# Expert pass of a mixture of experts: combination and first turn between the two up products, second turn inside the gathering, and a last pass of its own

**Profiler page.** One profiled execution on the slowest core, in us unless ns is written; L12 is line 12 of the kernel. 1 busy time (PEld: TensorE's weight loads), 2 busy tenths in 40 slices (PEclk: granted clock), 3 DMA queues, 4 the chain that ended last, 5 costly groups with the idle time before them and its releaser, 6 DMA issues.

```text
span 1930.2 us, 29833 instructions
## 1 busy us (share of the span) xinstructions
PE 1823.0 (94%) x12120; PEld 1248.1 (65%) x12120; DVE 745.5 (39%) x1574; ACT 615.4 (32%) x1095; POOL 85.7 (4%) x104
## 2 busy tenths in 40 slices
PE   5999999999999999998999999999999999999997
PEld 4855899999899998868444445444444444444446
DVE  2575677556577645375112112122121121221216
ACT  3456555444455535374111111011011111110115
POOL 0010111000111101001000000000000000000002
PEclk8999999999999999898999999999999999999998
DMA  9638555564465554206999999999999999999991
GB/s 393 250 157 342 224 178 188 183 235 168 179 225 178 194 181 165 88 1 243 375 424 426 425 425 427 425 427 426 425 428 426 426 427 426 426 427 425 427 424 46
DMA packets 64941, 592.80 MB, mean 307 GB/s; under 512 B 6000, under 2 KB 9328, under 8 KB 10448
## 3 DMA queue, kind: packets, MB, share of 16 engines
q1 hardware_dynamic: 64416, 589.75, 75.2%
q10 hardware_dynamic: 432, 1.71, 0.2%
HBM read 590.39 MB, written 1.05 MB: 306 GB/s over the span
## 4 chain that ended last, share of the span: by engine, by line
PE 52%; DMA 28%; DVE 10%; ACT 7%; issue 2%; SPq 1%; ACTq 0%; POOL 0%; DVEq 0%
DMA ring<-in_experts 27%; PE ps L2367 15%; DVE wd_lo L1179 6%; ACT wd_hi L718 4%; PE ps L2377 3%; PE ps L1856 3%; PE ps L1852 3%; PE ps L1853 3%; PE ps L2354 2%; PE ps L2132 2%; PE ps L2127 2%; PE ps L2128 2%; PE ps L1906 2%; PE ps L1870 1%; PE ps L1871 1%
## 5 line engine op out<-in xcount | busy, mean ns | idle before, releaser
L2367 PE MATMUL ps<-ring,A 128*64 128x512 f32 x2112 | 468.6, 597 | 38.8 <-ACT A L1061 22.8
L2367 PEld LDWEIGHTS ps<-ring,A 128*64 128x64 f32 x2112 | 169.0, 137 | 333.6 <-issue 332.8
L1715 DVE TENSOR_TENSOR A<-ps,W 128x512 f32<-128x512 f32 x66 | 45.4, 688 | 788.8 <-PE ps L2404 788.8
L1179 DVE TENSOR_TENSOR wd_lo<-ring,wd_hi 128x2048 fp32r<-128x2048 f32 x107 | 244.7, 2290 | 185.4 <-ACT wd_hi L718 185.4
L1852 PE MATMUL ps<-aL_hi,wd_hi 128*128 128x256 f32 x1040 | 256.8, 285 | 3.7 <-ACT wd_hi L718 2.0
L1853 PE MATMUL ps<-aL_lo,wd_hi 128*128 128x256 f32 x1040 | 254.9, 283 | 0.0
L718 ACT ACTIVATE wd_hi<-ring 128x2048 fp32r<-128x2048 f32 x107 | 203.8, 1905 | 118.2 <-PE ps L2132 69.8
L2377 PE MATMUL ps<-ring,A 128*64 128x512 f32 x1056 | 233.9, 595 | 0.0
L1852 PEld LDWEIGHTS ps<-aL_hi,wd_hi 128*128 128x128 f32 x1040 | 199.3, 192 | 6.5 <-issue 5.2
L1853 PEld LDWEIGHTS ps<-aL_lo,wd_hi 128*128 128x128 f32 x1040 | 199.5, 192 | 0.1
L1050 ACT ACTIVATE A<-ps 128x512 f32<-128x512 f32 x66 | 39.4, 597 | 472.6 <-PE ps L2367 472.6
(11 more groups left out here) (365 smaller groups left out, 2178.9 us busy)
## 6 DMA issues: line engine op xcount, KB each, us to landing
ring<-in_experts SPq DMA_DIRECT2D x198, 2048.0 KB, 17.2
ring<-in_weights SPq DMA_DIRECT2D x161, 1024.0 KB, 5.0
hT<-in_x SPq DMA_DIRECT2D x1, 1024.0 KB, 7.6
hT<-in_ctx SPq DMA_DIRECT2D x1, 1024.0 KB, 15.0
hT<-in_weights SPq DMA_DIRECT2D x1, 1024.0 KB, 5.9
tab<-in_tables ACTq DMA_DIRECT2D x1, 768.0 KB, 10.5
out<-aT SPq DMA_DIRECT2D x2, 384.0 KB, 2.5
A<-in_tables SPq DMA_DIRECT2D x1, 548.0 KB, 6.4
```

The source lines that it names most:

```text
L1179: dve.tensor_tensor(wd_lo[:, b], cell(PLAN[name]["first"][k]["cell"]), wd_hi[:, b].bitcast(F32), ALU.subtract).then_inc(split_lo, 1)
L1715: dve.tensor_tensor(m_gl[:, j].rearrange("p c h n -> p (c h) n"), ps[:, 6 + j, :].rearrange("p (c n) -> p c n", c=8), b_up[:, bass.ds(e * ...
L2367: mm = pe.matmul(ps[h * CAP:(h + 1) * CAP, 4 + j, :], xg[:, c, :], w[:, c, h], start=(c == 0), stop=(c == KC - 1))
```

**Starting point.**

| | before |
|---|---|
| median of 3 runs | 1932.92 us |
| the profiled execution's own time | 1932.22 us |
| its span in the profile | 1930.2 us |
| PE (TensorE matmul) busy | 1823.0 us, 94% |
| VectorE / ScalarE busy | 745.5 us / 615.4 us |
| up product, line L2367, 2112 matmuls | 468.6 us |
| down product, line L2377, 1056 matmuls | 233.9 us |
| gathering, line L2354, 1088 matmuls | 128.6 us |
| combination, line L2388, 528 matmuls | 65.9 us |

**Computes.**

```python
D_MODEL, N_EXPERTS, TOP_K = 1024, 32, 4
D_FF_2, SWIGLU_LIMIT, SWIGLU_ALPHA = D_MODEL, 7.0, 1.702

def moe(x, w_router, b_router, w_up, b_up, w_down, b_down):
    ...
    logits = (xf @ w_router + b_router).astype(jnp.float32)
    top_v, top_i = lax.top_k(logits, TOP_K)
    w = jax.nn.softmax(top_v, axis=-1)
    ...
    h = lax.ragged_dot(xs, w_up, sizes) + b_up[sorted_e]
    g, lin = jnp.split(h, 2, axis=-1)
    g = jnp.minimum(g, SWIGLU_LIMIT)
    lin = jnp.clip(lin, -SWIGLU_LIMIT, SWIGLU_LIMIT)
    act = g * jax.nn.sigmoid(SWIGLU_ALPHA * g) * (lin + 1.0)
    y = lax.ragged_dot(act, w_down, sizes) + b_down[sorted_e]
    y = y * w.reshape(-1)[order][:, None].astype(y.dtype)
    return jax.ops.segment_sum(y, tok, num_segments=n).reshape(B, T, D)

# in the second block
h = h + moe(rmsnorm(h, ln2[i]), w_router[i], b_router[i], w_up[i], b_up[i], w_down[i], b_down[i])
h = h + (p[i] @ w_ple[i]) * jax.nn.sigmoid(rmsnorm(h, ln_ple[i]) @ w_ple_gate[i])
```

**Modification.** On TensorE a pass is now: first up product, combination, turn of the first half of `u`, second up product, turn of the weighted one-hots, two chunks of the gathering, turn of the second half, the other six chunks, down product. The two turns write banks 6 and 4 (before 6 and 7), the gathering bank 7 (before 5), the down product bank 5 (before 4). The wait for `y` stands only in front of the combination. The turn of the routing weights moves behind the first up product of pass 0. The last pass gets a body of its own, which gathers nothing. ScalarE's order follows; in the last pass it rounds gate cell 0 ahead of the `y` copy and cell 1 behind it, and VectorE splits cell 1 behind the residual.

```diff
--- before.py
+++ after.py
@@ -47,6 +47,7 @@
 NE, TOP_K = 32, 4
 CAP = 64
 SPILL = 1
+TURN_BANKS, GATHER_BANK, DOWN_BANK = (6, 4), 7, 5
 PASSES = NE + SPILL
 LATER = (T - CAP) // CAP
 LIMIT, ALPHA = 7.0, 1.702
@@ -471,7 +472,7 @@
         turned_out, turned_ready = sem("turned_out"), sem("turned_ready")
 
 
-        MOE_SEMS = dict(oh=(1, 1, 0), ohw=(0, 1, 0), gather=(1, 1, 0), xg=(1, 1, 0), fed=(0, MCELLS, 0), u=(0, 2, 0),
+        MOE_SEMS = dict(oh=(1, 1, 0), ohw=(0, 1, 0), gather=(0, 1, 0), xg=(0, 1, 0), fed=(0, MCELLS, 0), u=(0, 2, 0),
                         turn=(0, 2, 0), glu=(0, 8, 0), sig=(0, 2, 0), act=(0, 2, 0), oht=(1, 1, 0), ohT=(1, 1, 0),
                         y=(1, 1, 0), comb=(0, 1, 0))
         moe = {k: sem("moe_" + k) for k in MOE_SEMS}
@@ -608,7 +609,8 @@
                         sp.wait_ge(moe["fed"], since(more, "fed") + p * MCELLS + pair_fed(m) - MCELLS)
                         load_pair(m, e)
 
-                sp.wait_ge(split_lo, split_count("gate", 1))
+                sp.wait_ge(split_lo, split_count("gate", 0))
+                sp.wait_ge(split_hi, split_count("gate", 1))
                 for k in range(2, 4):
                     sp.wait_ge(landed[k], PLAN["gate"]["first"][k]["landed"])
                 passes(sp, more, again)
@@ -1042,34 +1044,43 @@
             def experts(M):
                 def copy_xg(p):
                     act.wait_ge(moe["gather"], since(M, "gather") + p + 1)
-                    act.activation(xg, ps[:, 5, :].rearrange("p (c n) -> p c n", c=KC), ACT.Copy).then_inc(moe["xg"], 1)
-
-                def one(p, e, tile=None, last=False):
-                    for j in range(2):
-                        act.wait_ge(moe["fed"], since(M, "fed") + p * MCELLS + 4 * j + 4)
-                        act.activation(u[:, j, :], ps[:, 4 + j, :], ACT.Copy).then_inc(moe["u"], 1)
-                    for j in range(2):
-                        act.wait_ge(moe["glu"], since(M, "glu") + p * 8 + 4 * j + 3)
-                        act.activation(m_sig[:, j], m_gl[:, j, :, 0, :], ACT.Sigmoid, scale=ALPHA).then_inc(moe["sig"], 1)
-                    copy_xg(p + 1)
+                    act.activation(xg, ps[:, GATHER_BANK, :].rearrange("p (c n) -> p c n", c=KC), ACT.Copy).then_inc(moe["xg"], 1)
+
+                def copy_u(p, j):
+                    act.wait_ge(moe["fed"], since(M, "fed") + p * MCELLS + 4 * j + 4)
+                    act.activation(u[:, j, :], ps[:, 4 + j, :], ACT.Copy).then_inc(moe["u"], 1)
+
+                def sigmoid(p, j):
+                    act.wait_ge(moe["glu"], since(M, "glu") + p * 8 + 4 * j + 3)
+                    act.activation(m_sig[:, j], m_gl[:, j, :, 0, :], ACT.Sigmoid, scale=ALPHA).then_inc(moe["sig"], 1)
+
+                def one(p, e, first=False, tile=None, last=False):
+                    copy_u(p, 0)
+                    if first:
+                        weights_turned()
+                    sigmoid(p, 0)
+                    copy_u(p, 1)
                     act.wait_ge(moe["oht"], since(M, "oht") + p + 2)
                     act.activation(ohT, ps[:, 6, 0:T], ACT.Copy).then_inc(moe["ohT"], 1)
+                    sigmoid(p, 1)
                     if last:
-                        for k in range(2):
-                            gate_round(k, split_hi)
+                        gate_round(0, split_hi)
+                    else:
+                        copy_xg(p + 1)
                     act.wait_ge(moe["fed"], since(M, "fed") + (p + 1) * MCELLS)
-                    act.activation(y, ps[:, 4, :], ACT.Copy).then_inc(moe["y"], 1)
+                    act.activation(y, ps[:, DOWN_BANK, :], ACT.Copy).then_inc(moe["y"], 1)
+                    if last:
+                        gate_round(1, split_hi)
                     if tile is not None:
                         act.wait_ge(pp_out, tile + 1)
-                        act.activation(oT2[:, tile, :], ps[:, 7, 0:T], ACT.Copy).then_inc(x_gained, 1)
+                        act.activation(oT2[:, tile, :], ps[:, 6, T:TT], ACT.Copy).then_inc(x_gained, 1)
 
                 copy_xg(0)
-                if M == main:
-                    weights_turned()
                 bring_in(ACT.Sigmoid, 2 + M)
                 if M == main:
-                    for p in range(TURNED):
-                        one(p, p, p - 1 if p else None)
+                    one(0, 0, True)
+                    for p in range(1, TURNED):
+                        one(p, p, tile=p - 1)
                     with act.Fori(TURNED, PASSES - 1) as p:
                         one(p, p)
                     one(PASSES - 1, PASSES - 1, last=True)
@@ -1712,7 +1723,7 @@
                         at = since(M, "glu") + p * 8 + 4 * j
                         g, l = m_gl[:, j, :, 0, :], m_gl[:, j, :, 1, :]
                         dve.wait_ge(moe["turn"], since(M, "turn") + p * 2 + j + 1)
-                        dve.tensor_tensor(m_gl[:, j].rearrange("p c h n -> p (c h) n"), ps[:, 6 + j, :].rearrange("p (c n) -> p c n", c=8),
+                        dve.tensor_tensor(m_gl[:, j].rearrange("p c h n -> p (c h) n"), ps[:, TURN_BANKS[j], :].rearrange("p (c n) -> p c n", c=8),
                                           b_up[:, bass.ds(e * 16 + 8 * j, 8)].unsqueeze(2).broadcast_to([P, 8, CAP]),
                                           ALU.add).then_inc(moe["glu"], 1)
                         dve.wait_ge(moe["glu"], at + 1)
@@ -1737,9 +1748,8 @@
                 dve.wait_ge(moe["comb"], PASSES)
                 experts(more)
                 dve.wait_ge(moe["comb"], since(more, "comb") + NE * LATER + 1)
-                for k in range(2):
-                    dve.wait_ge(again_hi, k + 1)
-                    gate_split(k, again_lo)
+                dve.wait_ge(again_hi, 1)
+                gate_split(0, again_lo)
 
             def gate_split(k, signal):
                 dve.tensor_tensor(g_lo[:, k], cell(k), g_hi[:, k].bitcast(F32), ALU.subtract).then_inc(signal, 1)
@@ -1758,7 +1768,7 @@
                         dve.wait_ge(norm_hi, x["split0"] + n)
                         dve.scalar_tensor_tensor(out=aL_lo[:, c, :], in0=hT[:, c, 0:T], scalar=vec("ln_ple", c, c + 1),
                                                  in1=aL_hi[:, c, :].bitcast(F32), op0=ALU.mult, op1=ALU.subtract).then_inc(norm_lo, 1)
-                for k in range(2, 4):
+                for k in range(1, 4):
                     dve.wait_ge(split_hi, split_count("gate", k))
                     gate_split(k, split_lo)
                 dve.wait_ge(norm_root, 7)
@@ -1828,9 +1838,8 @@
             plain_residual(w_out_done, lambda n: ps[:, n, 0:T])
             n_route = route()
             experts(main, n_route)
-            for k in range(2):
-                dve.wait_ge(split_hi, split_count("gate", k))
-                gate_split(k, split_lo)
+            dve.wait_ge(split_hi, split_count("gate", 0))
+            gate_split(0, split_lo)
             if_more(dve, more_experts)
             ple()
 
@@ -2347,15 +2356,23 @@
             def experts(M):
                 landings = 16 * PASSES * M
 
-                def gather(first=False):
-
-                    for c in range(KC):
+                def gather(chunks, first=False):
+
+                    for c in chunks:
                         for s in range(2):
-                            mm = pe.matmul(ps[:, 5, c * CAP:(c + 1) * CAP], xt[:, s, c * P:(c + 1) * P], oh[:, s, :],
+                            mm = pe.matmul(ps[:, GATHER_BANK, c * CAP:(c + 1) * CAP], xt[:, s, c * P:(c + 1) * P], oh[:, s, :],
                                            start=(s == 0), stop=(s == 1))
                             if first and c == 0 and s == 0:
                                 mm.then_inc(moe["oht"], 1)
-                    mm.then_inc(moe["gather"], 1)
+                    if c == KC - 1:
+                        mm.then_inc(moe["gather"], 1)
+
+                def turn(j, p):
+
+                    pe.wait_ge(moe["u"], since(M, "u") + p * 2 + j + 1)
+                    for c in range(4):
+                        mm = pe.transpose(ps[:, TURN_BANKS[j], c * P:(c + 1) * P], u[:, j, c * P:(c + 1) * P], ident)
+                    mm.then_inc(moe["turn"], 1)
 
                 def up(j, p):
 
@@ -2374,7 +2391,7 @@
                     pe.wait_ge(pair_landed[4 + kh], landings + 16 * p + 16)
                     for c in range(4):
                         for h in range(2):
-                            mm = pe.matmul(ps[h * CAP:(h + 1) * CAP, 4, :], m_act[:, 4 * kh + c, :], w[:, c, h],
+                            mm = pe.matmul(ps[h * CAP:(h + 1) * CAP, DOWN_BANK, :], m_act[:, 4 * kh + c, :], w[:, c, h],
                                            start=(kh == 0 and c == 0), stop=(kh == 1 and c == 3))
                     mm.then_inc(moe["fed"], 2)
 
@@ -2391,53 +2408,58 @@
                                 mm.then_inc(half_sum, 1)
                     mm.then_inc(moe["comb"], 1)
 
```

(39 more changed lines are left out.)

**Estimate beforehand.** The prediction took the weight stream (426 GB/s) to bound the steady passes, so only the end gains: 5.2 us, of which ScalarE gives 1.9 back. Sum: 1932.9 - 3.3 + 0.8 (clock) = 1930.4 us, range 1926 to 1935.

**After the run.** New time over old: 0.9976, so close to no change.

The kernel after the change takes 1927.1 us (median of 11 runs, 1925.37 to 1929.68); the kernel before takes 1931.68 us beside it (median of 11). The ratio is 0.9976, 95% interval 0.9968 to 0.9984, so 4.6 us are gone. In the two profiled executions the span went from 1930.2 to 1925.2 us.

The account below looks back on a forecast made before the run.

Parts of the forecast that it names:

- The steady passes bring nothing: Steady passes: the weight stream takes 29.5 us a pass against about 28.5 us of TensorE work, so 32 passes gain nothing.
- The down product ends 5.2 us earlier: End of the last pass: about 8.5 instead of 13.7 us remain from second up product to end of down product.
- The sum: Whole kernel: 1932.9 us less 3.3 us for earlier gate products plus 0.8 us for the clock, giving 1930.4 us.
- ScalarE gives 1.9 us back: Last pass: gate cell 1 is rounded after the y copy, ahead of cell 2 and the first aL_hi, costing 1.9 us.
- The wait ahead of the gate products grows to 4 us, with a longer half-clock stretch: Ahead of the gate products: wait from 2.65 to about 4 us; granted clock at 0.50, earlier seen for 3.2 or 12 us.
- the 0.8 us taken off for the clock: Gate products: average allowance of 0.8 us off the gain for the clock standing at 0.50 after the longer wait.
- Within 0.3%: Whole kernel: time within 0.3% of the kernel before, chance 0.71; faster by over 0.3% had 0.20, slower 0.09.

**Why the prediction came out right, and where it missed.**

**The main cause.** The gain is made in the last pass, on TensorE, after the last up weights have landed. From the start of the second up product to the end of the down product the kernel took 20.80 us before and takes 15.46 us after. With the last pass and the gate order alone changed, and the other 32 passes as they were, it took 15.46 us too, and the time was 0.9980 of the kernel before, where the whole change has 0.9976. Two things make up the 5.34 us. With the new order but the superfluous gathering put back it took 18.38 us, and the time was 0.9992 of the kernel before, so the order gives 2.42 us and leaving out the gathering then 2.92 us.

**The steady passes bring nothing: right.** The argument was that the weights come at 426 GB/s, about 29.5 us for a pass, and TensorE needs less. After the change the stream still moves 426 GB/s. From the issue of the first pair of pass 1 to the second up product of the last pass went 940.54 us before and 940.33 us after. Between 930 and 1860 us TensorE no longer waits for the `y` copy (22.8 us before) and waits for weights instead (32.0 us, before 14.4).

**The down product ends 5.2 us earlier: right.** Counted from the second up product it was 5.34 us, from 20.80 to 15.46, and 5.66 us on the clock, with 0.32 us of an earlier stream in that execution. The sum took the gathering as 3.68 us and the order as the rest. It did not see that the two depend on each other: with the gathering alone left out, in the old order, only 1.70 us were gained, as the down product then waited 1.01 us for VectorE's activation of the first half. The total came out right because the change moves that turn ahead of the second up product.

**ScalarE gives 1.9 us back: wrong.** The prediction let the first gate product follow the first `aL_hi`, which follows ScalarE's rounding of gate cells 1 and 2, and so expected it only 3.3 us earlier. It came 5.58 us earlier. The delay by ScalarE is real but smaller, and it is not on the path: `aL_hi` itself came 4.39 us earlier (1891.20 to 1886.81), 1.27 less than the 5.66 of the down product. Before the change the first `aL_lo`, which follows `aL_hi`, had been ready 1.55 us ahead of the product. What held the product was TensorE's own conditional branch behind the last pass, around code for further expert passes that is not entered. It takes 3.55 us in the profile, starts while the last combination runs and so moves with the `y` copy. With the branch left out on TensorE in the kernel before, the product started 1.40 us earlier, 0.15 us behind `aL_lo`. With both gate cells rounded ahead of the `y` copy in the kernel after, the first `aL_hi` came 0.19 us earlier and the product 1.11 us later. The added rounding thus falls into the time of the branch. It now nearly fills it: `aL_lo` is ready at 1887.81, 0.37 us ahead of the product. The failing step is the term of 1.9 us: it put ScalarE's rounding on the path to the gate products and the branch at nothing. It took the profile's word for what ended the wait, `aL_lo`, though another row had it ready long before.

The Trainium skill ("Runtime: NRT & Kernel Launch", section on instruction fetch mechanics) says that a taken branch whose target lies outside the window already fetched has to load the target's page before execution goes on. The traces agree as far as they go. In each of the six executions with the branch a transfer of 0.02 MB on an instruction queue (q8) starts 1.0 to 1.2 us behind the branch's start, and with the branch left out there is none until 1.0 us behind the first gate product. But ScalarE and VectorE, which skip code of their own, took 54 and 67 ns, and no run shows how much of TensorE's 3.6 us is the fetch.

**The wait ahead of the gate products grows to 4 us, with a longer half-clock stretch: wrong.** The forecast added the 1.9 us of ScalarE to the wait, which would even make 4.55. The wait stayed, 2.65 us before and 2.73 us after, since the branch goes with the combination. The stretch at a granted clock of 0.50 (1.2 instead of 2.4 GHz) is there in both, and the window from 1887 to 1900 us has a mean of 0.87 in both. What the clock did take came later, in two groups of four small sums of the last norm. Before, and then after:

```profile
1921.11 0.58 PE L2478 MATMUL ps<-tab,W 128*128 128x1 f32 x4 [2.16 <-POOL W L666]
1921.76 0.60 PE L2482 MATMUL ps<-tab,sq 128*128 128x1 f32 x4
```

```profile
1915.49 0.99 PE L2500 MATMUL ps<-tab,W 128*128 128x1 f32 x4 [2.17 <-POOL W L668]
1916.34 0.99 PE L2504 MATMUL ps<-tab,sq 128*128 128x1 f32 x4
```

The granted clock was 1.00 from 1921 to 1922 us before, and 0.50 from 1915.5 to 1917.4 us after. From the first of these sums to the next matmul behind them it took 0.59 us longer, which is the difference between 5.58 us at the gate product and 5.0 us in the span. That the 0.8 us taken off for the clock had about the right size was luck, and it is not shown that the change caused the slower sums: this stretch took 2.32 to 2.91 us in the seven executions of all kernels.

**The sum.** 1930.4 us were predicted, 1927.1 measured. Of the 3.3 us between them 1.2 lie in the kernel before, which measured 1931.68 us beside the new one and not 1932.92. The other 2.1 us are what the ScalarE term took away too much, 1.9 us, and small differences. "Within 0.3%" was right with 0.24%, but not by a wide margin: the gain was put at 2.5 us and measured 4.6, and the interval reaches from 0.16% to 0.32%.

**What to carry to other kernels.**

Where a stream of weights sets the pace, a better order of the compute pays only behind the last landing: look at what the last pass does that nobody needs, and at which waits its order leaves there. Work that seems superfluous may cover another engine's latency, so count the removal and the new order together and not one by one. When a profile puts a wait to an operation that ended well ahead of it, look for what the engine's own queue did in between, a branch above all, before that wait is used in a sum.

**What the hardware showed that was not expected.**

- The same conditional branch, not entered, took 54 ns on ScalarE, 67 ns on VectorE and 3386 to 3786 ns on TensorE's queue in six executions. In each of them the next matmul started 0.1 to 0.2 us behind its end.
- After nearly the same wait the clock fell in one run and not in the other. With 2.73 us the kernel after ran its first gate products at 0.50, with 2.74 us the kernel with both gate cells rounded ahead of the `y` copy stayed at 1.00. To the first small sum of the last norm it took 27.31 and 25.86 us from there. From the first gate product to the end of the span the executions took 35.2 to 37.0 us, so that differences of a microsecond between two single executions say nothing here.
- Spans differ by how early the stream runs. The second up product of the last pass started between 1866.3 and 1870.3 us in seven executions, while its distance from the first issue of pass 1 stayed between 940.3 and 940.8 us in all of them.
